# Retention and pooling trunk: seven block products for eight in the value and gate projections of heads 1 to 7

**Profiler page.** The page is one execution under the profiler, slowest core; times in us unless marked ns, Lnnn a source line. Parts: engine busy times, 40 slices in busy tenths (PEclk is TensorE's granted clock), DMA queues, the critical chain, the costliest instruction groups (busy, mean ns, idle before and its releaser), DMA issues.

```text
span 1555.3 us, 18899 instructions
## 1 busy us (share of the span) xinstructions
PE 1542.1 (99%) x6872; PEld 1276.7 (82%) x6872; DVE 1020.4 (66%) x1250; ACT 873.9 (56%) x1027; POOL 4.6 (0%) x12
## 2 busy tenths in 40 slices
PE   9999999999999999999999999999999999999997
PEld 7888888888888888888888888888888888888885
DVE  6866666666666666667756585775577557755665
ACT  6455554635555463545767556654664466446843
POOL 0000000000000000000000000000000000000000
PEclk9999999999999999999999999999999999999999
DMA  9575555647556654755566666755765566555651
GB/s 382 218 240 192 176 204 197 206 166 239 189 175 207 200 199 173 231 189 180 194 222 212 204 220 197 236 191 190 225 210 210 189 216 217 214 203 189 219 194 75
DMA packets 117367, 318.40 MB, mean 205 GB/s; under 512 B 78752, under 2 KB 78768, under 8 KB 81872
## 3 DMA queue, kind: packets, MB, share of 16 engines
q1 hardware_dynamic: 116480, 314.35, 59.5%
q0 software_dynamic: 704, 3.27, 0.5%
q10 hardware_dynamic: 144, 0.26, 0.0%
HBM read 297.40 MB, written 2.10 MB: 193 GB/s over the span
## 4 chain that ended last, share of the span: by engine, by line
PE 98%; DVE 1%; DMA 0%; ACT 0%; issue 0%; SPq 0%; DVEq 0%; ACTq 0%
PE accA L410 12%; PE accA L412 12%; PE accA L411 12%; PE accC L410 11%; PE accC L411 11%; PE accC L412 11%; PE accB L410 9%; PE accB L411 9%; PE accB L412 9%; PE side L426 1%; DMA w_raw<-in_second_dram 0%; PE side L466 0%; PE side L465 0%; PE side L464 0%; PE side L455 0%; PE side L456 0%
## 5 line engine op out<-in xcount | busy, mean ns | idle before, releaser
L1034 DVE TENSOR_TENSOR w_lo<-w_raw,w_hi 128x1024 fp32r<-128x1024 f32 x550 | 666.4, 1223 | 395.9 <-ACT w_hi L675 393.5
L675 ACT CAST w_hi<-w_raw 128x1024 fp32r<-128x1024 f32 x550 | 574.6, 1053 | 527.3 <-PE accA L412 199.3
L410 PE MATMUL accA<-w_hi,xa_hi 128*128 128x512 f32 x508 | 197.8, 389 | 0.7 <-DVE w_lo L1034 0.7
L410 PE MATMUL accC<-w_hi,xa_hi 128*128 128x512 f32 x508 | 197.7, 389 | 0.0
L412 PE MATMUL accA<-w_hi,xa_lo 128*128 128x512 f32 x508 | 197.6, 389 | 0.0
L411 PE MATMUL accA<-w_lo,xa_hi 128*128 128x512 f32 x508 | 197.6, 389 | 0.0
L412 PE MATMUL accC<-w_hi,xa_lo 128*128 128x512 f32 x508 | 197.6, 389 | 0.0
L411 PE MATMUL accC<-w_lo,xa_hi 128*128 128x512 f32 x508 | 197.6, 389 | 0.0
L410 PEld LDWEIGHTS accA<-w_hi,xa_hi 128*128 128x128 f32 x508 | 95.4, 188 | 20.8 <-issue 1.1
L412 PEld LDWEIGHTS accC<-w_hi,xa_lo 128*128 128x128 f32 x508 | 95.4, 188 | 19.8
L411 PEld LDWEIGHTS accA<-w_lo,xa_hi 128*128 128x128 f32 x508 | 95.4, 188 | 19.8
(11 more groups left out here) (229 smaller groups left out, 2207.6 us busy)
## 6 DMA issues: line engine op xcount, KB each, us to landing
w_raw<-in_stream_dram SPq DMA_DIRECT2D x274, 1024.0 KB, 4.8
h<-in_x_dram SPq DMA_DIRECT2D x4, 512.0 KB, 13.3
xT_raw<-in_xT_dram SPq DMA_DIRECT2D x3, 512.0 KB, 14.3
dec<-in_decay_dram POOLq DMA_DIRECT2D x1, 1024.0 KB, 9.0
fgain<-in_final_gain_dram POOLq DMA_DIRECT2D x1, 1024.0 KB, 7.1
out_dram<-emb SPq DMA_DIRECT2D x1, 1024.0 KB, 3.8
halvesT_e<-halves_e SPq DMA_TRANSPOSE x56, 5.1
w_raw<-in_second_dram SPq DMA_DIRECT2D x1, 512.0 KB, 6.1
```

Of the source, the lines that this page charges most:

```text
L410: pe.matmul(acc[pair][t][:, 0:n], xh, wh, start=first and b == 0, stop=False)
L675: act.copy(w_hi[:, r % RING, :], w_raw[:, r // 2, (r % 2) * 1024:(r % 2 + 1) * 1024]).then_inc(hi_ready, 1)
L1034: dve.tensor_tensor(w_lo[:, r % RING, :], w_raw[:, r // 2, (r % 2) * 1024:(r % 2 + 1) * 1024], w_hi[:, r % RING, :].bitcast(F32), ALU.subt ...
```

**Timings so far.**

| what | value |
| --- | --- |
| time, median of 3 (lowest to highest) | 1557.36 us (1557.27 to 1557.65) |
| span of the profiled execution | 1555.3 us |
| TensorE busy | 1542.1 us, 99% |
| TensorE weight loads | 1276.7 us, 82% |
| VectorE busy | 1020.4 us, 66% |
| ScalarE busy | 873.9 us, 56% |
| HBM read | 297.40 MB, 193 GB/s over the span |

**Reference program.**

```python
q, k, v, g = jnp.split(xn @ w_in, [h * dk, 2 * h * dk, 2 * h * dk + h * dv], axis=-1)
...
q = rotate_pairs(q, cos, sin)
k = rotate_pairs(k, cos, sin) * (dk ** -0.5)
...
scores = jnp.einsum('bnihd,bnjhd->bnhij', qc, kc) * inner_decay
y_inner = jnp.einsum('bnhij,bnjhv->bnihv', scores, vc)
...
y = ((y - mu) * lax.rsqrt(var + GN_EPS)).reshape(b, s, h * dv).astype(xn.dtype)
return (jax.nn.silu(g) * y) @ w_out
```

**Change tried.** In heads 1 to 7, the first 8 of the 16 row tiles of the value and gate projections are seen as a 2 by 2 block product: two position tiles, two halves of four row tiles, and the two weights `v` and `g`. The eight block products (four row tiles each, one position tile) are replaced by seven (`M1` to `M7`), on sums of the weight blocks and on sums of the input blocks (`f1` to `f4`, formed once in head 0). They form one run of 14 units of 6 matmuls between the values' other units and the output projection. The weight sums are formed on VectorE in eight additions of 128x1024; three partial results are copied out of PSUM by ScalarE, and VectorE applies them to banks C and B. The first four units of a head become half units, so the pieces of 1 MB stay aligned with the ring. The banks of the output projection, and the places of the work around the units, change as the diff shows.

```diff
-HEAD_STEPS = 3 + RS_STEPS
-O_RET = (HEADS - 2) * NC
+HEAD_STEPS = 5 + RS_STEPS
+QUADS = 4
+FORMS = 4
+V_REST = KD_U + UNIT
+BLOCK = V_REST + KD_U // 2
+PRODUCTS = ("M1", "M3", "M6", "M5", "M7", "M2", "M4")
+OUT = BLOCK + len(PRODUCTS) * QUADS // UNIT
+G_REST = OUT + NC * RO_U
+HEAD_S = G_REST + KD_U // 2
+MORE = (HEADS - 1) * (HEAD_S - HEAD_U)
+LAST_LO = tuple(2 * q + 3 for q in range(6)) + tuple(BLOCK + 2 * PRODUCTS.index(m) + 1 for m in ("M1", "M7", "M4", "M2")) + tuple(range(OUT + 1, HEAD_S, 2))
+SUMS = 2 * FORMS
+SCORES_C = 1
...
+        t1_raw = at("t1_raw", 32, [P, UNIT, UNIT * COL], F32)
+        t2_raw = at("t2_raw", 24, [P, UNIT, UNIT * COL], F32)
...
+            def head_pieces(hd, base):
+                for q in range(HEAD_U // 2):
+                    if q in (6, 10):
+                        sp.wait_ge(halves_ready, hd * 4 + (q // 4 * 2 - 4))
+                        sp.sem_inc(turn_begun, 1)
+                        transpose_halves(in_emb, halvesT_landed)
+                    sp.wait_ge(lo_ready, base + (LAST_LO[q - RAW] + 1 - (HEAD_S if q < RAW else 0)))
+                    sp.dma_start(w_raw[:, q % RAW, :], rounds[hd * (HEAD_U // (2 * RAW)) + ((RET1 - HEAD_U) // (2 * RAW) + q // RAW),
+                                                              q % RAW, :, :]).then_inc(w_landed[q % RAW], 16)
...
+            def half_unit(u, base, pair, k, first):
+                pe.wait_ge(lo_ready, base + (u + 1))
+                for t in range(TT):
+                    xh = xa_hi[:, k, t * P:(t + 1) * P]
+                    xl = xa_lo[:, k, t * P:(t + 1) * P]
+                    pe.matmul(acc[pair][t][:], xh, w_hi[:, u % RING, 0:COL], start=first, stop=False)
+                    pe.matmul(acc[pair][t][:], xh, w_lo[:, u % RING, 0:COL], start=False, stop=False)
+                    mm = pe.matmul(acc[pair][t][:], xl, w_hi[:, u % RING, 0:COL], start=False, stop=False)
+                mm.then_inc(unit_used, 1)
+            def block_product(u, base, bank, hi, lo, first, last):
+                for i in range(QUADS // UNIT):
+                    s = (u + i) % RING
+                    pe.wait_ge(lo_ready, base + (u + i + 1))
+                    for b in range(UNIT):
+                        j = i * UNIT + b
+                        wh = w_hi[:, s, b * COL:(b + 1) * COL]
+                        pe.matmul(bank, hi[:, j, :], wh, start=first and j == 0, stop=False, skip_group_check=True)
+                        pe.matmul(bank, hi[:, j, :], w_lo[:, s, b * COL:(b + 1) * COL], start=False, stop=False, skip_group_check=True)
+                        mm = pe.matmul(bank, lo[:, j, :], wh, start=False, stop=last and j == QUADS - 1, skip_group_check=True)
+                    mm.then_inc(unit_used, 1)
+            def quads(hd, base):
+                left, right = slice(0, QUADS), slice(QUADS, 2 * QUADS)
+                t0, t1 = slice(0, P), slice(P, SEQ)
+                at_u = {m: BLOCK + i * (QUADS // UNIT) for i, m in enumerate(PRODUCTS)}
+                block_product(at_u["M1"], base, side[0][:], xa_hi[:, left, t0], xa_lo[:, left, t0], True, True)
+                block_product(at_u["M3"], base, acc["C"][0][:], f_hi[3], f_lo[3], False, True)
+                pe.wait_ge(snap_ready, hd * 3 - 2)
+                block_product(at_u["M6"], base, side[0][:], f_hi[1], f_lo[1], False, True)
+                block_product(at_u["M5"], base, side[1][:], f_hi[0], f_lo[0], True, True)
+                pe.wait_ge(snap_ready, hd * 3 - 1)
+                block_product(at_u["M7"], base, side[0][:], f_hi[2], f_lo[2], False, True)
+                pe.wait_ge(g_read, hd)
+                block_product(at_u["M2"], base, acc["B"][0][:], xa_hi[:, right, t0], xa_lo[:, right, t0], True, True)
+                block_product(at_u["M4"], base, acc["B"][1][:], xa_hi[:, right, t1], xa_lo[:, right, t1], True, True)
...
             def head(hd, base):
-                pe.wait_ge(qk_read, hd)
-                for u in range(KD_U):
-                    unit(u, base, "A", xa_hi, xa_lo, u * UNIT, u == 0, u == KD_U - 1)
-                pe.wait_ge(v_ready, hd)
-                for u in range(KD_U):
-                    unit(KD_U + u, base, "C", xa_hi, xa_lo, u * UNIT, u == 0, u == KD_U - 1)
-                pe.wait_ge(g_read, hd)
+                pe.wait_ge(a_read, hd * 3 - 2)
+                for k in range(UNIT * UNIT):
+                    half_unit(k, base, "A", k, k == 0)
+                for u in range(UNIT * UNIT, V_REST):
+                    unit(u, base, "A", xa_hi, xa_lo, (u - UNIT) * UNIT, False, u == V_REST - 1)
+                pe.wait_ge(c_read, hd * 3 - 2)
+                for u in range(V_REST, BLOCK):
+                    unit(u, base, "C", xa_hi, xa_lo, 2 * QUADS + (u - V_REST) * UNIT, u == V_REST, u == BLOCK - 1)
+                pe.wait_ge(f_ready, FORMS)
+                quads(hd, base)
                 pe.wait_ge(yT_ready, hd)
                 for c in range(NC):
+                    if c == 0:
+                        pe.wait_ge(a_read, hd * 3 - 1)
                     if c == 1:
-                        pe.wait_ge(qk_read, hd + 1)
+                        pe.wait_ge(c_read, hd * 3 - 1)
                     if c == 2:
-                        pe.wait_ge(v_ready, hd + 1)
+                        pe.wait_ge(a_read, hd * 3)
                     if c == 3:
-                        pe.wait_ge(o_read, hd * NC - (NC - 2))
+                        pe.wait_ge(c_read, hd * 3)
                     for k in range(RO_U):
-                        unit(2 * KD_U + c * RO_U + k, base, "BACA"[c], oT_hi, oT_lo, k * UNIT, k == 0, k == RO_U - 1)
-                    if c == 2:
+                        unit(OUT + c * RO_U + k, base, "ACAC"[c], oT_hi, oT_lo, k * UNIT, k == 0, k == RO_U - 1)
+                    if c == SCORES_C:
+                        pe.wait_ge(snap_ready, hd * 3)
                         scores(hd)
-                o = NC * RO_U
-                for u in range(KD_U):
-                    unit(2 * KD_U + o + u, base, "B", xa_hi, xa_lo, u * UNIT, u == 0, u == KD_U - 1)
-                    if u == 4:
-                        values(hd)
-                        pe.wait_ge(o_read, hd * NC)
+                    if c == NC - 1:
+                        values(hd, hd * 3 - 1)
+                pe.wait_ge(b_fixed, hd * 2)
+                for u in range(G_REST, HEAD_S):
+                    unit(u, base, "B", xa_hi, xa_lo, 2 * QUADS + (u - G_REST) * UNIT, False, u == HEAD_S - 1, onto=True)
...
+            def snapshot(dst, used):
+                act.wait_ge(unit_used, used)
+                act.copy(dst[:], side[0][:]).then_inc(snap_ready, 1)
...
+            def head(hd, base):
+                for u in range(HEAD_S):
+                    if u == BLOCK + 5:
+                        snapshot(snap_s1, base + (BLOCK + 2))
+                    if u == BLOCK + 9:
+                        snapshot(snap_u2, base + (BLOCK + 6))
+                    if u == BLOCK + 13:
+                        snapshot(snap_u3, base + (BLOCK + 10))
+                    head_hi(hd, u, base)
+                    if u == 3:
                         g_sigmoid(hd - 1, base)
-                    if not first and u == 4:
+                    if u == 5:
                         y_halves(hd - 1)
-                    if not first and u == KD_U + 3:
+                    if u == 10:
                         y_words(hd - 1)
-                    if not first and u == KD_U + 4:
+                    if u == 13:
                         qk_halves(hd)
-                    if not first and u == 2 * KD_U + 4:
+                    if u == 24:
                         qk_words(hd)
-                    if first and u == 16:
-                        qkT_hi_part(hd)
-                    if u == (2 * KD_U + o if not first else 20):
+                    if u == 28:
+                        act.wait_ge(c_fixed, hd * 2)
+                        v_hi_part(hd, base + BLOCK)
+                    if u == 34:
                         pr_hi_part(hd)
-                    if u == 2 * KD_U + 2:
-                        if first:
-                            act.wait_ge(rs_ready, 1)
-                        v_hi_part(hd, base + 2 * KD_U)
...
+            def head_lo(u, base):
+                dve.wait_ge(hi_ready, base + (u + 1))
+                n = COL if u < UNIT * UNIT else UNIT * COL
+                if u < UNIT * UNIT:
+                    src = w_raw[:, 0, u * COL:(u + 1) * COL]
+                elif u < BLOCK or u >= OUT:
+                    r = u - UNIT if u < BLOCK else u - (OUT - 5 * UNIT * UNIT)
+                    src = w_raw[:, r // 2 % RAW, (r % 2) * 1024:(r % 2 + 1) * 1024]
+                else:
+                    m, i = divmod(u - BLOCK, QUADS // UNIT)
+                    src = block_raw(PRODUCTS[m])[:, i * 1024:(i + 1) * 1024]
+                dve.tensor_tensor(w_lo[:, u % RING, 0:n], src, w_hi[:, u % RING, 0:n].bitcast(F32), ALU.subtract).then_inc(lo_ready, 1)
```

(172 more changed lines are left out.)

137 lines of the change are left out of this document (103 added, 34 removed).

**Forecast.** TensorE was taken to set the time before, with the change's cost on VectorE. Seven heads of 9 us lateness less 2.7 us saved gave +44 us, taken as 40: 1598 us, range 1574 to 1618.

**Effect.** New time over old: 1.0421, so slower.

The changed kernel takes 1622.82 us (median of 4 runs, 1621.95 to 1623.75) against 1557.32 us before (1557.04 to 1557.65): ratio 1.0421, 95% interval 1.0406 to 1.0436. It is 65.5 us slower. The forecast of slower held; 1622.82 lies above the range of 1574 to 1618.

A forecast was written before the change was run, and what follows sets the result against it.

The forecast's parts named there:

- The forecast of slower: Whole kernel: predicted 1598 us, with chances of slower 0.86, same 0.04 and faster 0.1.
- the saving: TensorE in seven heads: 12 matmuls fewer a head, 2.72 us each head, 19 us in all.
- the length of the block on VectorE: Block of 14 units: VectorE needs 27 us for splits, sums and correction, against 19 us of TensorE.
- The correction of bank C: VectorE, before the next unit can be split: about 2.7 us of the 27 us.
- how late VectorE enters the block: VectorE some 0.4 us late at unit 13, about 9 us late at the first unit of the output projection.
- The wait for the piece: Before the first sum: its piece is issued only when unit 9 is split and needs 4.8 us to land.
- The round figure of 40 us: Total added time over seven heads: the sum gave +44 us, or +27 with the lead kept; 40 was taken.
- The lower bound, with the whole lead kept: First output projection unit: VectorE still 6 us late; the sum used 7 x (6.5 - 2.7) = +27 us.
- The rival of the prediction: Block: VectorE keeps its lead, sums fit its idle time, TensorE waits under 1 us a head; about 1544 us; faster given 0.1.

**Why the prediction was right about the side and too low about the size.**

**The cause.** VectorE becomes the engine that TensorE waits for, in heads 1 to 7. The change takes 12 matmuls, 2.7 us, off TensorE in each of these heads and puts 18.2 us of work on VectorE (59.9 to 78.0 us busy in one head), most of it where TensorE uses a unit every 1.36 us instead of 2.72. TensorE, which waited for nothing in heads 1 to 7 of the kernel before, now waits 11.3 us a head, and a head takes 99.1 us for 90.5. With the weight sums and corrections cut to 8 of their columns, the two early sums later and the input sums shortened, the kernel took 1559.7 us instead of 1622.8: 63.1 of the 65.5 us come from this work and its place. When, beside that, ScalarE put the transposed queries and keys together from their 16-bit halves (the "turned words") after the block and not in it, the kernel took 1545.5 us, 11.6 us below the kernel before. So the saving of seven products for eight is real, and TensorE's short units and bank handovers don't eat it. The rest of the added work, 7.2 us a head on VectorE and mostly the splits of six more units, was still done there.

**Right: the saving.** 19 us over seven heads were forecast. In that last kernel they show as 11.6. A head took 88.7 us there, against 90.5 - 2.7 = 87.8 with nothing lost: 0.9 us a head, 6.5 us in all, went to a cast delayed at unit 30, and 0.7 us to a wait in head 0.

**Right: the length of the block on VectorE.** 27 us against 19 us of TensorE were forecast, from 1.15 us between starts of two subtractions of 128x1024. Measured are 27.1 us, at 1.14 us for each of 20 operations. The Trainium skill, in "VectorE: DVE Perf Modes", section "The TRN2 errata — SBUF-src ops pay a fixed extra latency per instruction", gives (N+151)/0.96 ns for a float32 addition of two tensors; an estimate from it for N = 1024 is 1224 ns. The trace agrees for one record, 1.22 us; the distance between starts is the smaller 1.14. The correction of bank C was put at 2.7 us in this sum; it takes 2.5. With the corrections of banks C and B cut to 8 columns the kernel took 1607.0 us, 15.9 less, 2.3 a head.

**Wrong: how late VectorE enters the block.** The prediction followed the order by hand and had VectorE 0.4 us late at unit 13 and about 9 us at the first unit of the output projection. Measured are 2.8 us (1.4 at unit 10, 1.4 at unit 13) and 10.9 us. From unit 13 on TensorE's wait grew by 8.1 us, where the forecast had about 8.6, so the step that failed is the way into the block. Two terms of it fell short. The wait for the piece that the first sum needs was worked out with the median landing of 4.8 us. The piece was issued as forecast, 0.2 us behind the split of unit 9, but landed 7.0 us after its issue, so VectorE waited 7.2 us. Another piece of 1 MB went out just ahead of it, and both were under way at once. Two DMA transposes, which held the same queue for 5.6 us, had kept that other piece back by 3.4 us. In the kernel before, two transposes hold the queue for 4.6 us, which could have been read from its trace. That two loads at once made the landing longer is likely and not shown. The second term was missing altogether: ScalarE copies the rotated queries and keys ahead of its cast of unit 14, and VectorE waits 1.9 us for that cast. This took what lead was left, for the split of unit 14 ended just as TensorE had finished unit 13. No run takes this wait away alone. With the two early sums moved behind the rotation, all work kept, the kernel took 1601.6 us: 21.3 us of the 65.5 hang on the wait for the piece and on these sums standing ahead of the rotation.

**Left out: head 0.** In head 0 of the changed kernel TensorE waits three times (0.6, 2.1 and 0.7 us between its starts), 3.5 us in all that no term of the sum had. The first two come behind the four input sums, ten operations of 0.7 us in a row on VectorE, and were gone where these were cut to four; the third follows the splits of their results and stayed. With them the account has 7 x (11.3 - 2.7) + 3.5 = 63.7 of the 65.5 us measured. The round figure of 40 us in place of the worked-out 44 made the miss a little larger. The lower bound, with the whole lead kept, stood as 6 us a head in the text and as 6.5 in the sum, and no run shows it.

**The rival of the prediction**, that VectorE keeps its lead and the sums fit into its idle time, fell at the first wait. VectorE idled 24 of 90 us before its splits in the kernel before. In the changed kernel it is idle 21 us a head, but 7.2 us of them lie in one wait where the order of its work lets it do nothing else.

**The terms are not independent.** With the weight sums alone cut to 8 columns the kernel took 1594.3 us, 28.6 less and not the 56 expected. Other waits stayed or came out: 2.6 us a head in the block, behind ScalarE's turned words, 2.3 us at the correction, and in most heads TensorE lost 1.6 us in a stretch with a granted clock of 0.61. When the words' place alone was changed in the full kernel, only 3.4 us were won: the waits at units 27 and 28 fell by 1.6 us, and one of 1.5 us came at unit 30, where the moved words delay a cast. The share that belongs to each of the parts depends on which of them is taken away first. That together they are the cause does not.

**What to carry to other kernels.**

Before TensorE's work is traded for vector work, compare the two engines in the stretch itself: here 14 units of 1.36 us stood against 27 us of VectorE, though VectorE was only 66% busy over the whole span of the kernel before. Units half as long halve the lead, in time, of a ring that holds as many of them, so a detour of 3.7 us that did no harm at 2.72 us a unit costs 2.6 us at 1.36. And an operation that waits for a load belongs where the load has had its time and where little stands behind it: moving two sums four units later, with nothing removed, gave back 21.3 of the 65.5 us.

**What was not expected of the hardware.**

- Two DMA transposes of 16-bit halves held the issuing queue for 5.6 us (4.3 us for the second), and a 1 MB load behind them went out 3.4 us after its slot was free. Of two loads of 1 MB issued within 0.95 us, the second landed 7.0 us after its issue, against a median of 4.8.
- In the kernel with the weight sums cut to 8 columns, waits of 1.9, 0.7 and 2.3 us within 10 us were followed by eight or nine matmuls 0.43 us apart, the 1.2 GHz level, in a stretch with a granted clock of 0.61, in most heads. The changed kernel waits longer in all, in shorter waits of up to 2.3 us spread over 40 us, and kept a granted clock of 1.00 in the head shown. The Trainium skill, "TensorE: Matmul & The Clock Gate", section "Wait — 56ns, not 53.3ns?", puts starts at N = 512 exactly 426.7 ns apart at the low level and 215.7 ns at the high one. The trace agrees at the low level (0.43 us); at the high one the distance here is 227 ns.
- After each wait the second matmul of TensorE starts 0.34 us after the first, not 0.23: each of the short waits costs 0.11 us beyond its own length.
